# Expert loop of a mixture-of-experts stage: scatter a block before gathering the block three ahead

## The edit

The two calls in GpSimd's loop change places. In one turn of the loop GpSimd now issues the three scatters of block n-4 first and then the three gathers of block n-1. The waits inside the two functions stay as they are.

```diff
                 gather(2)
                 gather(3)
                 with e.Fori(4, last + 4) as n:
+                    scatter(n)
                     gather(n)
-                    scatter(n)
```

## The program it belongs to

```python
def block(args):
    tok, e = args
    xb = h[tok]
    return (jax.nn.silu(xb @ w1[e]) * (xb @ w3[e])) @ w2[e]

out = lax.map(block, (slot_tok.reshape(nb, MOE_BLOCK), block_exp))
y = jnp.zeros((T, D_MODEL), jnp.float32).at[slot_tok].add(
    out.reshape(-1, D_MODEL).astype(jnp.float32) * slot_w[:, None])
```

## Where the time went without the edit

| What | Value |
| --- | --- |
| Median of 3 runs (lowest, highest) | 1498.55 us (1498.05, 1501.0) |
| Profiled execution: its own time, its span | 1497.38 us, 1495.6 us |
| PE busy | 1389.8 us (93% of the span) |
| VectorE busy | 672.4 us (45%) |
| GpSimd busy | 570.6 us (38%) |
| ScalarE busy | 310.7 us (21%) |
| DMA traffic | 317.63 MB, mean 212 GB/s over the span |

### Profiler output for the unedited kernel

One profiled execution on the slowest core, in us unless ns is written; L12 is line 12 of the kernel. 1 busy time (PEld: TensorE's weight loads), 2 busy tenths in 40 slices (PEclk: granted clock), 3 DMA queues, 4 the chain that ended last, 5 costly groups with the idle time before them and its releaser, 6 DMA issues. The chain is left out here.

```text
span 1495.6 us, 33810 instructions
## 1 busy us (share of the span) xinstructions
PE 1389.8 (93%) x13777; PEld 980.1 (66%) x13777; DVE 672.4 (45%) x1354; ACT 310.7 (21%) x844; POOL 570.6 (38%) x453
## 2 busy tenths in 40 slices
PE   8999999989998999999999758999999989999984
PEld 4688888866676667877776534666666756666641
DVE  4756888933325566776665271111121112111127
ACT  1311010122013444434442100110110011000115
POOL 4212424312223324554432012545455445544455
PEclk9999999999999999999999869999999999999998
DMA  6343233253136132222221199999999999999835
GB/s 246 91 111 91 62 89 89 75 172 94 49 102 254 74 99 114 78 85 75 103 92 43 71 410 371 391 396 396 401 398 395 383 402 398 394 392 398 337 54 217
DMA packets 129717, 317.63 MB, mean 212 GB/s; under 512 B 48780, under 2 KB 86796, under 8 KB 103768
## 3 DMA queue, kind: packets, MB, share of 16 engines
q1 hardware_dynamic: 109576, 294.30, 52.2%
q0 software_dynamic: 18896, 17.54, 5.5%
q10 hardware_dynamic: 1152, 4.52, 0.8%
HBM read 277.79 MB, written 47.35 MB: 217 GB/s over the span
## 5 line engine op out<-in xcount | busy, mean ns | idle before, releaser
L2553 PE MATMUL bank<-sb_arena 128*32 128x256 f32 x6336 | 351.0, 380 | 11.8 <-DVE sb_arena L2666 5.9
L2553 PEld LDWEIGHTS bank<-sb_arena 128*32 128x32 f32 x6336 | 229.7, 110 | 127.1 <-issue 11.3
L508 PE MATMUL bank<-sb_arena 128*128 128x276 f32 x1008 | 235.0, 395 | 0.0
L2530 POOL DMA_INDIRECT d_acc<-sb_arena,sb_oidx x96 | 152.1, 1584 | 199.2 <-ACT sb_arena L2626 170.9
L508 PEld LDWEIGHTS bank<-sb_arena 128*128 128x128 f32 x1008 | 191.0, 190 | 44.0
L2567 PE MATMUL bank<-sb_arena 128*32 128x256 f32 x3072 | 172.5, 379 | 11.9 <-ACT sb_arena L2626 11.7
L2567 PEld LDWEIGHTS bank<-sb_arena 128*32 128x32 f32 x3072 | 110.9, 110 | 69.9 <-ACT sb_arena L2626 10.8
L2523 POOL DMA_INDIRECT sb_arena<-d_x,sb_idx x105 | 108.8, 1037 | 103.8 <-DVE sb_idx L2652 69.0
L1254 PE MATMUL bank<-sb_arena 128*128 128x512 f32 (+1 forms) x288 | 133.7, 596 | 0.9 <-DVE sb_arena L1876 0.9
L2671 DVE TENSOR_SCALAR sb_oidx<-sb_slot 128x3 int32 x32 | 5.6, 174 | 271.2 <-DMA d_acc<-sb_arena,sb_oidx 270.5
L2626 ACT ACTIVATE sb_arena<-bank,sb_arena 128x256 f32<-128x256 f32 x96 | 38.6, 472 | 381.9 <-DVE sb_arena L2672 372.5
(11 more groups left out here) (399 smaller groups left out, 1848.5 us busy)
## 6 DMA issues: line engine op xcount, KB each, us to landing
sb_arena<-w SPq DMA_DIRECT2D x192, 1024.0 KB, 19.5
sb_arena<-w_conv SPq DMA_DIRECT2D x28, 512.0 KB, 5.1
sb_arena<-d_conv SPq DMA_DIRECT2D x7, 1792.0 KB, 7.4
d_conv<-sb_arena SPq DMA_DIRECT2D x22, 512.0 KB, 3.3
sb_arena<-d_gam SPq DMA_DIRECT2D x8, 768.0 KB, 5.0
d_x<-sb_arena SPq DMA_DIRECT2D x9, 512.0 KB, 2.6
sb_arena<-xT ACTq DMA_DIRECT2D x8, 552.0 KB, 9.2
sb_arena<-w_out SPq DMA_DIRECT2D x8, 512.0 KB, 7.7
```

The costliest lines, as they stand in the source:

```text
L508: last = e.matmul(bank[at + t][:, 0:HT // 2], weights[:, k, :], x[:, k, HT // 2 * t:HT // 2 * t + HT // 2], start=(k == 0), stop=(k == HK ...
L2530: e.indirect_dma_start(rows_out, bass.IndirectOffsetOnAxis(ap=oidx[:, r:r + 1], axis=0), eo[:, r, :], None, bounds_check=4 * TO - 1, oob_i ...
L2553: mm = e.matmul(bank[UPB + r][j * CG:(j + 1) * CG, 0:2 * P], xgT[:, 2 * q + k, r * CG:(r + 1) * CG], w13[s][q][:, k, j, :], start=(q == 0 ...
```

## Measured

New time over old: 1.0776, so slower.

The changed kernel takes 1617.63 us (median of nine runs, 1611.95 to 1623.5) against 1500.39 us for the kernel before, measured beside it: 1.0776 times as long, with a 95% interval of 1.0755 to 1.0798. That is slower by 117 us. The profiled execution after has a span of 1614.2 us.

The account below looks back on a forecast made before the run. Several bounds held at once (PE busy 95.76 of 100 us, DMA 397 GB/s); the new round 18.59 + 2.42 + 1.80 = 22.8, less 1.1, is 21.7 us, 5.4 over 16.3 for 31 steps: +167, 1665 us, range 1595 to 1720.

Parts of the forecast that it names:

- The step that this round closes: VectorE's in-order transpose, gate and index copy chain scatter, gather, landing and eviction into one round of 21.7 us a block.
- The step that the change makes the gather wait for a newer block: In GpSimd's loop, the gather of block b+1 now stands behind the scatter of b-2, one block newer; nothing is removed.
- the landing: Gathered rows arriving for VectorE's transpose (L2658): forecast to start 18.59 us after the scatter began, before taking off 1.1 us.
- a guess of 1.1: Microseconds taken off the 22.8 us round, since weights requested at a slower pace should crowd the indirect transfers less.
- the gate's term: On VectorE, from the start of the transpose (L2658) to the end of L2666: 2.42 us of the round.
- way to the other side: Gather there 12.0 us after scatter's start, round stays 16.3 us, time 1498 us; chance within 0.2% 0.02, faster 0.03.

## Looking back

### Why the prediction was right in kind and too large in size

The forecast was 1665 us, range 1595 to 1720, and slower with a chance of 0.95. Measured were 1617.63 us: slower, and inside the range; the loss was 117 us where 167 were forecast.

**The main cause.** After the change the rows of a block are asked for only when a block one newer than before has been evicted and scattered. The loop is the old sequence with every gather one block later. VectorE transposes those rows ahead of the next index copy, so that scatter, gather, landing, transpose, gate, index copy, eviction and next scatter follow one another, and no other step of this round can begin while the rows are on their way. A block takes 19.9 us instead of 16.3, 31 times, which is 112 of the 117 us; VectorE's wait for gathered rows goes from 55.5 to 498.9 us.

**The step that this round closes: right.** In the trace after, the index copy waits for no transfer of its own, and the transpose ahead of it waits for the gather in 31 of 34 turns. With the index copy moved ahead of the transpose, the kernel took 1582.64 us. That frees 35 us; the other 82 stay because a second chain takes over, which the prediction did not look for: scatter, gather, transpose, both matmul stages, eviction and scatter, 37.75 us over two blocks.

**The step that the change makes the gather wait for a newer block, and that this wait costs: right.** With the old sequence and only that wait added, the kernel took 1592.97 us, 92 us above the kernel before. It pays on another round than the changed kernel, since there the gather's issue of 4.0 us stands between an eviction and its scatter; so the run shows that the newer wait costs in either order, and not how large the changed kernel's round is. A rival is that the rows come late because they are sent behind the scatter's transfers. While weights load, they were there 8.57 us after the gather's start with the gather first and 9.94 us in the changed kernel, so that place goes with 1.4 us of the landing. But it is not new: before the change the gather was sent right behind a scatter too, in most rounds.

**The term that was mis-sized: the landing.** The round was forecast as 18.59 us from scatter to transpose, less a guess of 1.1, plus 2.42 to the end of the gate, plus 1.80: 21.7 us. Measured were 15.2 us on the mean to the transpose, 2.81 to the index copy (0.38 us of issue were left out of the sum) and 1.8: 19.9 us. So the landing was 2.3 us too long and the gate's term 0.4 us too short, which hid some 12 us of the error by luck; (21.7 - 19.9) x 31 = 56 us covers the 50 us of error, less a few us outside the loop. The 18.59 us had been read where the DMA was full, at 397 GB/s. The loop that the change lengthens asks for weights more slowly, and the DMA moves 324 GB/s from 940 to 1495 us: a weight load of 1 MB lands 7.4 us after its issue (median), where it took 19.5, and the transpose starts between 14.0 and 18.5 us after the scatter. In the middle, where for one block no weights are loaded, it starts after 11.6 us, and there it waited for PE, so the rows were in by then. The prediction named this effect and gave it 1.1 us, a third of what it was.

**How much hangs on the weights' traffic: shown.** With the weights' loads cut to an eighth, the rows are there 11.4 us after the scatter in the changed order; it takes 1501.72 us and the old order 1483.83 us (one run each). So of the 117 us between the two orders 18 remain when the DMA moves 80 GB/s. The forecast's way to the other side was that with the rows there within 12.0 us the time stays at 1498 us. With the rows there after 11.4 us the changed order took 1501.72 us, so the condition was nearly right; the kernel's own weights do not allow it. The Trainium skill, page "DMA: Bandwidth & Descriptors", section "Queues, rings and completion order", says that each DMA engine takes turns between the queues that have work. That would let indirect transfers wait behind weights; the landings of 15.2 and 11.4 us agree, but no run here shows the turns themselves.

**PE's clock: a consequence.** After a wait of 6.39 us the first matmul stage took 13.44 us, and 10.57 after one of 0.56 us; the mean granted clock from 1200 to 1300 us fell from 0.98 to 0.91, between the levels of 1.2 and 2.4 GHz, and the stage was busy 32 us longer. But with products in PE's wait that brought the granted clock to 1.00 the kernel took 1612.89 us, 5 us less, within the spread of the runs, and the rows came 15.0 us after the scatter where it was 15.2. The stage is not on the round from scatter to scatter.

**What stays open.** Why single landings lie anywhere between 14.0 and 18.5 us while weights load was not tried. That the landings shorten because the weights' traffic lets up is shown by the run with an eighth of it; by which mechanism is not shown.

### What to carry to other kernels

When two calls in an in-order engine's loop change places, write down for each operation which older block it now stands behind, and then follow every other engine's order until the chain meets itself: a prefetch one block shorter can turn hidden latency into the length of the loop. A latency read under full traffic will tend to be too long for a loop that this latency slows, since the slower loop asks for less: here 18.6 us became 15.2 on the mean. Time that appears on an engine off that loop, here PE's longer stage, is not a part of the loss until a run that takes it away moves the time.

### What the runs showed of the hardware

The lower clock came with short waits: after 6.39 us without work the stage of 192 matmuls took 13.44 us, and 10.57 us after 0.56 us without work, although PE was busy for 85% of the stretch. For the same three gathers behind three scatters, all issued in 9.4 us, the transpose that waits for the rows began 1.2 us after the last issue ended with no weights in flight, 2 us with the DMA moving 80 GB/s, and 4.6 to 9.1 us while weights loaded, with the DMA moving 324 GB/s.
